# Moving two steps of a hand-ordered decoder kernel, feeding the feed-forward input in five steps to three products, and storing the result as three quarters and a quarter

## The chip, the cores and the metric

The kernel runs on all 8 cores of one Trainium2 chip, the same program on each with its own share of the data. No core waits for another. The metric is device time in microseconds of the slowest core, median of the runs.

## The reference, cut to what matters

One decoder layer over a prompt of 1024 tokens and over 8 short sequences of 8 new tokens each, with a cache of 4096 tokens. All of it is 32-bit floating point.

```python
def merge_branches(x, oa, ob, ga, gb, w_b_up, w_out, post_g):
    m = jax.nn.sigmoid(ga) * oa + jax.nn.sigmoid(gb) * (ob.astype(x.dtype) @ w_b_up)
    return x + rmsnorm(m @ w_out, post_g)

def swiglu_ffn(x, pre_g, w_gu, w_down, post_g):
    u = rmsnorm(x, pre_g) @ w_gu
    y = (jax.nn.silu(u[..., :FFN_HIDDEN]) * u[..., FFN_HIDDEN:]) @ w_down
    return x + rmsnorm(y, post_g)

qa, ka, va, qb, kb, vb, ga, gb = project(rmsnorm(xp, mix_pre_norm[l]), w_in[l], pos_p)
oa = diff_finish(diff_attn_prompt(qa, ka, va, lam), subln_w[l], lam_init, xp.dtype)
...                      # three dilated window groups from qb, kb, vb, combined by their denominators
xp = merge_branches(xp, oa, combine_groups(outs, lses), ga, gb, w_b_up[l], w_out[l], mix_post_norm[l])
xp = swiglu_ffn(xp, ffn_pre_norm[l], w_gu[l], w_down[l], ffn_post_norm[l])
```

The same is then done for the new tokens, whose differential attention reads the paged cache. `D_MODEL` is 1024, the hidden width of the feed-forward part 2816, a head component 64 wide.

## The kernel before, in words

Each core owns 128 prompt tokens and one of the 8 short sequences, 136 tokens (`OWN`). It computes keys and values of all 1024 prompt tokens, since its queries attend to them, and queries, gates, output projection and feed-forward part only for its own 136.

The first part, `prompt`, is a list of steps that `prompt_schedule()` writes out. A step is a triple of a kind and two numbers: `("k", 3, 1)` is the second of six key products of section 3, `("v", 3, 7)` the last of eight value tiles of section 3, `("d_score", n, 0)` and `("d_values", n, 0)` products of the new tokens with pages of the cache, `("exp", u, 0)`, `("combine", u, 0)`, `("turn_a", u, g)` and `("values", u, 0)` the softmax, its sums, the transposition of four blocks of probabilities and the product with the values for attention unit u. Sections 0 to 2 are the three window groups, sections 3 to 6 pairs of heads of the differential branch. Units 0 to 3 are the heads of the window groups; two of them are scored together by a step `pair`. Units 4 to 11 are the differential heads. The list is the same for TensorE, VectorE and ScalarE: every engine walks through it from the front and does its own share of each step, so the place of a step in the list is its place in the queue of each engine. `second_units_later`, the last pass but one over the list, moves single steps, and that is what the change extends.

Products (`k`, `v`, `d_score`, `d_values`, ...) alternate between two PSUM banks, `p_z0` and `p_z1`. ScalarE copies each out (L1286 for keys, L1307 for values), and TensorE starts a product only once the one two places before it has been copied. Turnings alternate in the same way between `p_t0` and `p_t1`, and ScalarE copies those of `turn_a` into `p_aT` (L1322). The product with the values (L1082) of a unit waits until all turnings of it are in `p_aT`.

A key or value product is three passes in reduced precision over a weight that has been split into a high and a low part. ScalarE makes the high part in four slices (`p_whi`, L1223), VectorE the low part (`p_wlo`, L1414). The split of the next weight runs while the last product of the current one is done, slice by slice as TensorE is through with them. In ScalarE's walk the four slices of the split stand at the head of the step that is that last product, before its copy.

The second part, `merge_and_ffn`, multiplies by weights from a ring of 8 buffers of 128x1024 numbers; SyncE loads the next unit (L1866) when the product that used the slot 8 units before has counted `s_y`. After the output projection TensorE computes the mean of squares (L1887, L1890), ScalarE takes the root, VectorE the reciprocal (L1998), and VectorE makes the feed-forward input `h2` from `y_gained` and `x_gained`, two operations for each pair of the 8 channel tiles (L2059, L2062). TensorE fills that time with 10 products that are not used (L1912). It then works on the first two feed-forward products side by side, pair by pair as `h2` comes (L1921), and on the remaining 42 one after the other (L1927). At the end VectorE scales and adds in two halves (L2031, L2034), and SyncE stores each half (L1869).

Instructions of fp32 products are counted twice in the records: eight steps of a 128x136 product are 16 records.

Of the kernel before, what the change touches and what calls it, by code (L numbers as in the profile page):

```python
# [14 lines left out]
ALU = mybir.AluOpType  # L15
# [8 lines left out]
P = 128  # L24
D = 1024
KT = D // P
# [3 lines left out]
OWN = P + DEC_T  # L30
# [4 lines left out]
AH, BH = 8, 4  # L35
# [174 lines left out]
def prompt_schedule():  # L210
# [148 lines left out]
    def second_units_later(steps):  # L359
# [18 lines left out]
        out.insert(out.index(("k", NG, 2)) + 1, first)  # L378
        return out
# [1406 lines left out]
def merge_and_ffn(nc, d, sb, ps, sem, keep, s_y_out, block):  # L1786
# [3 lines left out]
    with ctx:  # L1790
# [51 lines left out]
        QUARTERS = [slice(k, k + 2) for k in range(0, KT, 2)]  # L1842
        LEAD, IDLE = 2, 10
# [18 lines left out]
        @block.sync  # L1862
        def _(sp):
            for u in range(U_GATE + RING, N_UNITS):
                sp.wait_ge(s_y, used(u - RING))
                sp.dma_start(ring[slot_of(u)][:, :], d["w_own"][u, :, :]).then_inc(s_w[slot_of(u)], 16)  # L1866
            for j, half in enumerate(HALVES):
                sp.wait_ge(s_x1, 2 + j + 1)
                sp.dma_start(d["y"][:, half, :], x[:, half, :]).then_inc(s_y_out, 16)  # L1869

        @block.tensor
        def _(pe):
# [44 lines left out]
            for q, pair in enumerate(QUARTERS):  # L1917
                pe.wait_ge(s_h2, q + 1)
                for out, w in lead:
                    for k in range(pair.start, pair.stop):  # L1920
                        mm = nc.tensor.matmul(out, w[:, k * P:(k + 1) * P], h2[:, k, :], start=(k == 0), stop=(k == KT - 1))  # L1921
                    if q == len(QUARTERS) - 1:
                        mm.then_inc(s_y, 1)
# [69 lines left out]
        def _(dve):  # L1993
# [31 lines left out]
            def add_normed(i, outputs, then):  # L2025
# [3 lines left out]
                for j, half in enumerate(HALVES):  # L2029
                    r = rstd[i][:, :].unsqueeze(1).broadcast_to([P, KT // 2, OWN])  # L2030
# [4 lines left out]
                    then(j, half)  # L2035
# [21 lines left out]
            for half in QUARTERS:  # L2057
                r = rstd[0][:, :].unsqueeze(1).broadcast_to([P, 2, OWN])
                nc.vector.tensor_tensor(y_gained[:, half, :], y_gained[:, half, :], r, ALU.mult).then_inc(s_n, 1)  # L2059
                norms += 1  # L2060
                dve.wait_ge(s_n, norms)
                nc.vector.tensor_tensor(h2[:, half, :], y_gained[:, half, :], x_gained[:, half, :], ALU.add).then_inc(s_h2, 1)  # L2062
            add_normed(0, OUTS, lambda j, half: None)
# [21 lines left out]
            add_normed(2, OUTS + DOWNS, lambda j, half: None)  # L2085
# [156 lines left out]
```

## Time and profile before

| what | us |
|---|---|
| median of three runs (590.58 to 631.29) | 591.1 |
| the profiled execution, device time | 590.98 |
| its slowest core (core 3), first to last instruction | 589.2 |
| its other cores | 585.3 to 587.1 |
| TensorE busy on core 3 | 570.3 (97%) |
| ScalarE, VectorE, GpSimd busy on core 3 | 198.2, 273.0, 91.1 |
| TensorE idle between 100 and 440 us of the span, on waits over 0.2 us | 4.5 |

A span is the time of one core from its first to its last instruction; the profiled execution took 1.78 us more than the longest span. Rows of the profile are for core 3 unless another is named. The share of busy time hardly tells anything here, as TensorE is busy nearly throughout. What matters is which single waits interrupt it, and those stand in the list of waits and, in order of time, in the timeline.

### The profile page before, as it was taken

Reading aid. Unit: us, or ns where it says so; the run is one execution under the profiler, and the core shown is the slowest. Engines: PE = TensorE matmul, PEld = TensorE weight load, DVE = VectorE, ACT = ScalarE, POOL = GpSimd, SP = SyncE. Lnnn points to the kernel's source line nnn. Section 1 sums busy time; section 2 is a strip of 40 time slices with the busy share of each in tenths; the row PEclk is TensorE's granted clock in tenths of the full one; section 3 lists DMA queues with packets and bytes.
Section 4 is the critical chain, followed back from the end, with each engine's and each line's share of the span. In section 5 each row is a group of like instructions: output and inputs, shape, how many; then the busy total and the mean of one; then the engine's idle time right before and its main releaser. Section 6 shows DMA issues by size and latency. Waiting matters only on the chain.

```text
span 589.2 us, 11717 instructions; the slowest of 8 cores (585.3 to 589.2 us)
## 1 busy us (share of the span) xinstructions
PE 570.3 (97%) x4761; PEld 520.7 (88%) x4761; DVE 273.0 (46%) x700; ACT 198.2 (34%) x454; POOL 91.1 (15%) x116
## 2 busy tenths in 40 slices
PE   7899999899999999999999999999999999999994
PEld 7899989798897978988898888988889999999994
DVE  2686996504552345642574344654561722221002
ACT  3885334423423333342244333334344200001111
POOL 3800220211221333232122221000000000000000
PEclk8999999989999999999999999999999999999999
DMA  8999526642637748685645534069977688888970
GB/s 221 296 321 296 139 72 189 219 144 72 226 95 254 228 127 252 226 254 163 204 154 194 184 132 145 30 207 332 303 215 258 202 277 283 292 276 280 313 253 38
DMA packets 35221, 123.21 MB, mean 209 GB/s; under 512 B 6000, under 2 KB 10000, under 8 KB 32176
## 3 DMA queue, kind: packets, MB, share of 16 engines
q1 hardware_dynamic: 25344, 83.30, 42.8%
q0 software_dynamic: 9824, 39.17, 21.3%
q8 instruction: 38, 0.62, 0.4%
q14 instruction: 15, 0.12, 0.1%
HBM read 119.94 MB, written 7.96 MB: 217 GB/s over the span
## 4 chain that ended last, share of the span: by engine, by line
PE 90%; DMA 2%; ACT 2%; DVE 2%; POOL 2%; issue 1%; SPq 1%; ACTq 0%; DVEq 0%
PE p_z L1020 21%; PE p_z L1000 17%; PE m_b L1927 13%; PE m_b L1943 7%; PE p_z L1131 5%; PE p_z L990 4%; PE p_t L1082 4%; PE p_z L1118 3%; PE p_scores L1045 3%; PE m_b L1907 2%; DMA p_prob<-xT 2%; PE p_z L1099 2%; PE p_t L1073 2%; PE p_z L1014 1%; POOL xg L871 1%
## 5 line engine op out<-in xcount | busy, mean ns | idle before, releaser
L1020 PE MATMUL p_z<-p_whi,h_hi 128*128 128x256 f32 x328 | 95.4, 291 | 0.6 <-ACT p_val L1307 0.5
L1020 PE MATMUL p_z<-p_wlo,h_hi 128*128 128x256 f32 x328 | 92.1, 281 | 0.0
L1020 PE MATMUL p_z<-p_whi,h_lo 128*128 128x256 f32 x328 | 91.9, 280 | 0.0
L1927 PE MATMUL m_b<-m_h,ring 128*128 128x136 f32 x672 | 78.2, 279 | 0.0
L1927 PEld LDWEIGHTS m_b<-m_h,ring 128*128 128x128 f32 x672 | 78.0, 190 | 0.0
L1000 PE MATMUL p_z<-h_hi,p_whi 128*128 128x344 f32 (+1 forms) x224 | 73.5, 328 | 2.0 <-ACT p_kT L1286 2.0
L1000 PE MATMUL p_z<-h_lo,p_whi 128*128 128x344 f32 (+1 forms) x224 | 71.1, 317 | 0.0
L1000 PE MATMUL p_z<-h_hi,p_wlo 128*128 128x344 f32 (+1 forms) x224 | 71.0, 317 | 0.0
L1020 PEld LDWEIGHTS p_z<-p_whi,h_hi 128*128 128x128 f32 x328 | 61.8, 188 | 10.0 <-issue 6.2
L1020 PEld LDWEIGHTS p_z<-p_wlo,h_hi 128*128 128x128 f32 x328 | 61.8, 188 | 0.0
L1020 PEld LDWEIGHTS p_z<-p_whi,h_lo 128*128 128x128 f32 x328 | 61.7, 188 | 0.0
L902 POOL DMA_INDIRECT p_pages<-cache_k,p_rows x32 | 31.4, 981 | 142.7 <-PE p_z L1099 125.4
L1000 PEld LDWEIGHTS p_z<-h_hi,p_whi 128*128 128x128 f32 x224 | 42.7, 191 | 7.1 <-ACT p_kT L1286 3.7
L902 POOL DMA_INDIRECT p_pages<-cache_v,p_rows x32 | 30.5, 952 | 84.2 <-PE p_z L1118 46.6
L1000 PEld LDWEIGHTS p_z<-h_hi,p_wlo 128*128 128x128 f32 x224 | 42.7, 191 | 0.0
L1000 PEld LDWEIGHTS p_z<-h_lo,p_whi 128*128 128x128 f32 x224 | 42.6, 190 | 0.0
L1943 PE MATMUL m_b<-m_hid,ring 128*128 128x136 f32 x352 | 40.9, 279 | 0.0
L1943 PEld LDWEIGHTS m_b<-m_hid,ring 128*128 128x128 f32 x352 | 40.8, 190 | 0.0
L1286 ACT ACTIVATE p_kT<-p_z 128x344 f32<-128x344 f32 (+1 forms) x28 | 12.4, 444 | 60.2 <-PE p_z L1000 60.2
L1307 ACT ACTIVATE p_val<-p_z,p_rstd 128x256 f32<-128x256 f32 x37 | 17.4, 472 | 43.4 <-PE p_z L1020 43.4
L1414 DVE TENSOR_TENSOR p_wlo<-p_raw,p_whi 128x512 fp32r<-128x512 f32 x36 | 24.5, 690 | 12.6 <-ACT p_whi L1223 11.6
L1983 ACT ACTIVATE m_silu<-m_gate 128x136 f32<-128x136 f32 x22 | 7.0, 317 | 64.3 <-DVE m_gate L2071 64.2
(313 smaller groups left out, 914.4 us busy)
## 6 DMA issues: line engine op xcount, KB each, us to landing
ring<-w_own SPq DMA_DIRECT2D x90, 512.0 KB, 4.9
p_raw<-w_sections SPq DMA_DIRECT2D x13, 1024.0 KB
old_win_sample<-state_win POOLq DMA_DIRECT2D x8, 512.0 KB
p_kT<-w_sections SPq DMA_DIRECT2D x3, 1024.0 KB, 11.8
p_pages<-xT SPq DMA_DIRECT2D x4, 516.0 KB, 14.1
p_prob<-w_sections SPq DMA_DIRECT2D x2, 1024.0 KB, 6.9
p_pages<-w_sections SPq DMA_DIRECT2D x2, 1024.0 KB, 8.3
p_raw<-w_own SPq DMA_DIRECT2D x4, 512.0 KB, 4.0
```

The lines of the kernel that those rows point to most:

```text
L902: pool.indirect_dma_start(pages[l % RING_A][:, j, :], None, src[:, :], bass.IndirectOffsetOnAxis(rows[:, g:g + 1], 0)).then_inc(s_page[l % ...
L990: mm = nc.tensor.matmul(z[:, 0:OWN], raw(l)[:, k, i * P:(i + 1) * P], xg[:, k, 0:OWN], start=(k == 0), stop=(k == KT - 1))
L1000: mm = nc.tensor.matmul(z[:, 0:cols.stop - cols.start], a[:, k, half * P:(half + 1) * P], b[:, k, cols], start=(k == 0 and part_ == 0), st ...
L1020: mm = nc.tensor.matmul(z[:, 0:CW], a[:, k, tok], b[:, k, :], start=(k == 0 and part_ == 0), stop=(k == KT - 1 and part_ == 2))
L1045: mm = nc.tensor.matmul(scores[:, c, b * P:(b + 4) * P], qT[half, h, 0:P], key_tiles(NG + h // 2, h % 2, half, b, 4), start=True, stop=True)
L1082: mm = nc.tensor.matmul(t[:, 0, :], aT[:, b, :], val[buf][:, at, half * P:(half + 1) * P], start=(b == 0), stop=(b == blocks_of(n) - 1))
L1118: mm = nc.tensor.matmul(z[32 * q:32 * q + 32, 0:256], d_pT[:, b, 32 * q:32 * q + 32], v, start=(b == 0), stop=(b == blocks - 1))
L1131: mm = nc.tensor.matmul(z[:, 0:OWN], w[:, k * P:(k + 1) * P], h_own[:, k, 0:OWN], start=(k == 0), stop=(k == KT - 1))
L1307: nc.scalar.activation(val[buf][:, at, :], z[:, 0:CW], ACT.Copy, scale=rstd_of(tiles_of(n)[i])).then_inc(s_evac, 1)
L1414: nc.vector.tensor_tensor(w_lo[:, ks, :], raw(l)[:, ks, :], w_hi[:, ks, :].bitcast(F32), ALU.subtract).then_inc(s_wlo, 1)
L1927: mm = nc.tensor.matmul(out, w[:, k * P:(k + 1) * P], h2[:, k, :], start=(k == 0), stop=(k == KT - 1))
L1943: mm = nc.tensor.matmul(out, w[:, k * P:(k + 1) * P], hid[:, f, :], start=(f == 0), stop=(f == FB - 1))
```

## The change

Five edits. The step `("exp", 1, 0)` moves to behind `("k", 3, 1)`. The step `("turn_a", 3, 2)` moves to behind `("d_values", 3, 0)`, which stands ahead of `("v", 3, 7)`. `h2` is made in five steps of 1, 1, 2, 2 and 2 channel tiles. Three feed-forward products are done side by side, and 9 unused products are issued in place of 10. The last scaling, adding and storing is cut at six of eight tiles.

```diff
@@ second_units_later, at its end
         first = ("turn_a", 0, 0)
         out.remove(first)
         out.insert(out.index(("k", NG, 2)) + 1, first)
+        for step, ahead in ((("exp", 1, 0), ("k", NG, 1)), (("turn_a", BH - 1, 2), ("d_values", BH - 1, 0))):
+            out.remove(step)
+            out.insert(out.index(ahead) + 1, step)
         return out
@@ merge_and_ffn
-        QUARTERS = [slice(k, k + 2) for k in range(0, KT, 2)]
-        LEAD, IDLE = 2, 10
+        STEPS = [slice(0, 1), slice(1, 2)] + [slice(k, k + 2) for k in range(2, KT, 2)]
+        PARTS_OUT = (slice(0, 3 * KT // 4), slice(3 * KT // 4, KT))
+        LEAD, IDLE = 3, 9
@@ SyncE
-            for j, half in enumerate(HALVES):
+            for j, half in enumerate(PARTS_OUT):
                 sp.wait_ge(s_x1, 2 + j + 1)
                 sp.dma_start(d["y"][:, half, :], x[:, half, :]).then_inc(s_y_out, 16)
@@ TensorE
-            for q, pair in enumerate(QUARTERS):
+            for q, pair in enumerate(STEPS):
                 pe.wait_ge(s_h2, q + 1)
                 for out, w in lead:
                     for k in range(pair.start, pair.stop):
                         mm = nc.tensor.matmul(out, w[:, k * P:(k + 1) * P], h2[:, k, :], start=(k == 0), stop=(k == KT - 1))
-                    if q == len(QUARTERS) - 1:
+                    if q == len(STEPS) - 1:
                         mm.then_inc(s_y, 1)
@@ VectorE
-            def add_normed(i, outputs, then):
+            def add_normed(i, outputs, parts_of_sum):
...
-                for j, half in enumerate(HALVES):
-                    r = rstd[i][:, :].unsqueeze(1).broadcast_to([P, KT // 2, OWN])
+                for half in parts_of_sum:
+                    r = rstd[i][:, :].unsqueeze(1).broadcast_to([P, half.stop - half.start, OWN])
...
-            for half in QUARTERS:
-                r = rstd[0][:, :].unsqueeze(1).broadcast_to([P, 2, OWN])
-                nc.vector.tensor_tensor(y_gained[:, half, :], y_gained[:, half, :], r, ALU.mult).then_inc(s_n, 1)
+            for step in STEPS:
+                r = rstd[0][:, :].unsqueeze(1).broadcast_to([P, step.stop - step.start, OWN])
+                nc.vector.tensor_tensor(y_gained[:, step, :], y_gained[:, step, :], r, ALU.mult).then_inc(s_n, 1)
...
-            add_normed(0, OUTS, lambda j, half: None)
+            add_normed(0, OUTS, HALVES)
...
-            add_normed(2, OUTS + DOWNS, lambda j, half: None)
+            add_normed(2, OUTS + DOWNS, PARTS_OUT)
```

The three places where instructions move, first on ScalarE at the first pair of window heads. `p_kT1<-p_z0` copies the key product `("k", 3, 1)` out, `p_prob` and `p_oA` with `p_st0` and `p_st1` are the exponentials of units 0 and 1, `p_dprob1` that of the new tokens. Before:

```order
L1331 ACTIVATE p_prob,p_st0<-p_prob,p_st0 128x1024 [waits p_bias]
L1331 ACTIVATE p_oA,p_st0<-p_oA,p_st0 128x128
L1331 ACTIVATE p_prob,p_st1<-p_prob,p_st1 128x1024 [waits p_bias]
L1331 ACTIVATE p_oA,p_st1<-p_oA,p_st1 128x128
L1286 ACTIVATE p_kT1<-p_z0 128x344 [waits p_product]
L1350 ACTIVATE p_dst<-p_dmax,p_dst 128x1 [waits p_decode_bias]
L1354 ACTIVATE p_dprob1,p_dst<-p_z1,p_dst 128x256
```

and with the change (line numbers of the new file, 3 higher here):

```order
L1334 ACTIVATE p_prob,p_st0<-p_prob,p_st0 128x1024 [waits p_bias]
L1334 ACTIVATE p_oA,p_st0<-p_oA,p_st0 128x128
L1289 ACTIVATE p_kT1<-p_z0 128x344 [waits p_product]
L1334 ACTIVATE p_prob,p_st1<-p_prob,p_st1 128x1024 [waits p_bias]
L1334 ACTIVATE p_oA,p_st1<-p_oA,p_st1 128x128
L1353 ACTIVATE p_dst<-p_dmax,p_dst 128x1 [waits p_turned,p_decode_bias]
L1357 ACTIVATE p_dprob1,p_dst<-p_z1,p_dst 128x256
```

The key copy has moved ahead of the two instructions of unit 1; nothing moved on TensorE or VectorE.

Second, ScalarE at the last value tile of section 3. `p_aT<-p_t0 128x128` copies the turning `("turn_a", 3, 2)`, `p_val1<-p_z1` the value tile, `p_whi` are the four slices of the next weight's split. Before:

```order
L1322 ACTIVATE p_aT<-p_t1 128x512 [waits p_turned]
L1367 ACTIVATE p_dval<-p_z0 128x256 [waits p_decode_added,p_product]
L1223 ACTIVATE p_whi<-p_raw0 128x512 [waits p_w_slices_used,p_w_in0] x3
L1223 ACTIVATE p_whi<-p_raw0 128x512 [waits p_product,p_w_in0]
L1307 ACTIVATE p_val1<-p_z1,p_rstd 128x256 [waits p_product]
L1322 ACTIVATE p_aT<-p_t0 128x128 [waits p_turned]
L1286 ACTIVATE p_kT0<-p_z0 128x344 [waits p_turned,p_new_tokens_copied,p_scored,p_product]
```

and with the change:

```order
L1325 ACTIVATE p_aT<-p_t1 128x512 [waits p_turned]
L1370 ACTIVATE p_dval<-p_z0 128x256 [waits p_decode_added,p_product]
L1325 ACTIVATE p_aT<-p_t0 128x128 [waits p_turned]
L1226 ACTIVATE p_whi<-p_raw0 128x512 [waits p_w_slices_used,p_w_in0] x3
L1226 ACTIVATE p_whi<-p_raw0 128x512 [waits p_product,p_w_in0]
L1310 ACTIVATE p_val1<-p_z1,p_rstd 128x256 [waits p_product]
L1289 ACTIVATE p_kT0<-p_z0 128x344 [waits p_turned,p_new_tokens_copied,p_scored,p_product]
```

The copy of the turning has moved ahead of the split and of the value copy. On TensorE the one transposition moves in the same way, from behind the 24 products of the value tile to ahead of them.

Third, TensorE where the feed-forward part starts; `m_b4`, `m_b5` and `m_b0` are the PSUM banks of products side by side. Before, the first steps:

```order
L1912 MATMUL m_aside<-ones 128x128 x10
L1921 MATMUL m_b4<-m_h2,ring6 128x136 [waits s_ring_in7,m_evacuated_act,m_h2,s_ring_in6]
L1921 MATMUL m_b4<-m_h2,ring6 128x136
L1921 MATMUL m_b5<-m_h2,ring7 128x136 x2
L1921 MATMUL m_b4<-m_h2,ring6 128x136 [waits m_h2]
```

and with the change:

```order
L1916 MATMUL m_aside<-ones 128x128 x9
L1925 MATMUL m_b4<-m_h2,ring6 128x136 [waits m_evacuated_act,s_ring_in7,s_ring_in0,m_h2,s_ring_in6]
L1925 MATMUL m_b5<-m_h2,ring7 128x136
L1925 MATMUL m_b0<-m_h2,ring0 128x136
L1925 MATMUL m_b4<-m_h2,ring6 128x136 [waits m_h2]
```

The first wait for `h2` is now for one tile, and three products follow each tile. The wait for the third ring slot and its bank stands ahead of all of them.

## Rows read from the trace of the kernel before

**Rows 1.** The page, busy time of each engine (share of the span, instructions), core 3.

```profile
PE 570.3 (97%) x4761; PEld 520.7 (88%) x4761; DVE 273.0 (46%) x700; ACT 198.2 (34%) x454; POOL 91.1 (15%) x116
```

**Rows 2.** Spans and granted clock of the cores.

```profile
core 3: 589.2 us, clock 0.992
...
core 6: 587.1 us, clock 0.994
```

**Rows 3.** Waits of TensorE, core 3: total us, times, longest us.

```profile
PE p_z L1000 <- ACT p_kT L1286: 2.0, 1, 2.0
PE p_t L1082 <- ACT p_aT L1322: 1.5, 1, 1.5
```

**Rows 4.** Waits of TensorE from 100 to 440 us, core 6.

```profile
PE p_z L1000 <- ACT p_kT L1286: 1.7, 1, 1.7
PE p_t L1082 <- ACT p_aT L1322: 1.2, 1, 1.2
```

**Rows 5.** Timeline at unit 1: start us, duration us, instruction, [idle before, releaser].

```profile
114.88 1.07 PE L1099 MATMUL p_z<-p_pages,qsA 128*32 128x256 f32 x16
...
115.91 1.13 ACT L1331 ACTIVATE p_prob<-p_prob,p_st 128x1024 f32<-128x1024 f32 x1
...
117.42 0.43 ACT L1286 ACTIVATE p_kT<-p_z 128x344 f32<-128x344 f32 x1
...
117.91 0.43 PE L1000 MATMUL p_z<-h_hi,p_whi 128*128 128x344 f32 x1 [1.96 <-ACT p_kT L1286]
```

**Rows 6.** Stretches: busy PE, PEld, DVE, ACT, POOL, granted clock, DMA share, GB/s.

```profile
120.00:121.00 1.00, 1.00 (x5) 1.00 (x4) 0.00 (x0) 0.00 (x0) 0.00 (x0) 0.50 0.82 291
...
123.00:124.00 1.00, 1.00 (x11) 0.98 (x9) 0.00 (x0) 0.46 (x2) 0.00 (x0) 1.00 0.00 0
```

**Rows 7.** Chain of waits, two key products: start us, us, what.

```profile
117.91 5.61 PE p_z L1000 x24
...
125.96 3.96 PE p_z L1000 x24
```

**Rows 8.** Timeline at the last value tile of section 3.

```profile
179.73 1.35 ACT L1223 ACTIVATE p_whi<-p_raw 128x512 fp32r<-128x512 f32 x2 [0.56 <-PE p_z L1020]
...
180.39 3.03 DVE L1414 TENSOR_TENSOR p_wlo<-p_raw,p_whi 128x512 fp32r<-128x512 f32 x4 [0.57 <-ACT p_whi L1223]
...
181.60 0.27 PE L1073 MATMUL p_t<-ident,p_oA 128*128 128x128 f32 x1
...
182.60 0.46 ACT L1307 ACTIVATE p_val<-p_z,p_rstd 128x256 f32<-128x256 f32 x1
182.96 0.27 ACT L1322 ACTIVATE p_aT<-p_t 128x128 f32<-128x128 f32 x1
183.33 2.25 PE L1082 MATMUL p_t<-p_val,p_aT 128*128 128x128 f32 x18 [1.46 <-ACT p_aT L1322]
```

**Rows 9.** Timeline where the feed-forward part starts.

```profile
456.98 0.44 DVE L2059 TENSOR_TENSOR m_y_gained<-m_y_gained,m_rstd 128x272 f32<-128x272 f32 x1
457.45 0.44 DVE L2062 TENSOR_TENSOR m_h<-m_y_gained,m_x_gained 128x272 f32<-128x272 f32 x1
457.81 0.44 DVE L2059 TENSOR_TENSOR m_y_gained<-m_y_gained,m_rstd 128x272 f32<-128x272 f32 x1
458.04 3.94 PE L1921 MATMUL m_b<-m_h,ring 128*128 128x136 f32 x32 [0.32 <-DVE m_h L2062]
```

**Rows 10.** Loads of the ring (L1866).

```profile
DMA to landing us min/median/max: 3.5/4.8/6.5
```

**Rows 11.** Timeline at the end.

```profile
583.42 0.72 DVE L2031 TENSOR_TENSOR m_y<-m_y,m_rstd 128x544 f32<-128x544 f32 x1
...
584.93 1.73 SPq L1869 DMA_DIRECT2D y<-x_own  x2
```

**Rows 12.** DMA issues: count, KB each, median us to landing.

```profile
y<-x_own SPq DMA_DIRECT2D x2, 272.0 KB, 2.1
```

**Rows 13.** Stretch in which the last store moves its data.

```profile
587.10:588.00 0.90, 0.00 (x0) 0.00 (x0) 0.00 (x0) 0.00 (x0) 0.00 (x0) 0.50 0.83 310
```

More of the change, by code:

```diff
@@ L2034, in add_normed @@
                     nc.vector.tensor_tensor(x[:, half, :], x[:, half, :], y[:, half, :], ALU.add).then_inc(s_x1, 1)
-                    then(j, half)
             nc.vector.tensor_tensor(gain_of_both[:, :], gains[:, POST_MIX, :], gains[:, PRE_FFN, :], ALU.mult).then_inc(s_both, 1)
@@ L2056, in _ @@
             dve.wait_ge(s_yg, OUTS)
-            for half in QUARTERS:
-                r = rstd[0][:, :].unsqueeze(1).broadcast_to([P, 2, OWN])
-                nc.vector.tensor_tensor(y_gained[:, half, :], y_gained[:, half, :], r, ALU.mult).then_inc(s_n, 1)
+            for step in STEPS:
+                r = rstd[0][:, :].unsqueeze(1).broadcast_to([P, step.stop - step.start, OWN])
+                nc.vector.tensor_tensor(y_gained[:, step, :], y_gained[:, step, :], r, ALU.mult).then_inc(s_n, 1)
                 norms += 1
                 dve.wait_ge(s_n, norms)
-                nc.vector.tensor_tensor(h2[:, half, :], y_gained[:, half, :], x_gained[:, half, :], ALU.add).then_inc(s_h2, 1)
-            add_normed(0, OUTS, lambda j, half: None)
+                nc.vector.tensor_tensor(h2[:, step, :], y_gained[:, step, :], x_gained[:, step, :], ALU.add).then_inc(s_h2, 1)
+            add_normed(0, OUTS, HALVES)
             add_squares(1, OUTS + 2)
```

## The prediction

> **What bounds the kernel now.** I read the page first: TensorE is busy 97% of the span of core 3 [rows 1]. Time can come from two places alone, a wait of TensorE that goes, or the ends of the program, and I looked for TensorE's waits. Their list [rows 3] is short. Past the opening, two stand out, 2.0 us before a key product (L1000) and 1.5 us before a product with values (L1082), each once; core 6 has the same two at 1.7 and 1.2 us [rows 4]. The timeline shows what ends each [rows 5, 8]. At the start of the feed-forward part TensorE waits 0.32 us [rows 9], and after its last product the end is a chain on VectorE and the last store [rows 11]. Last, the spans: core 3 takes 589.2 us and decides; core 6 takes 587.1 us [rows 2]. The reason for most of that difference is in the granted clock: core 3 alone has a stretch at 0.50, the level of 1.2 GHz, around 120 us, and is back at 1.00 at 123 us [rows 6]. TensorE had stood idle for 1.96 us just before [rows 5].
>
> The sum is made against 590.98 us, the device time of the profiled execution, 1.78 us more than its longest span. The median of the runs, 591.1, is 0.1 us above it.
>
> **The change, part by part.**
>
> Edit 1, the exponential of unit 1 behind the key copy. TensorE's products of the new tokens (L1099) start at 114.88 and end at 115.95. The next key product needs bank `p_z0`, that is the key copy, which ScalarE begins only at 117.42, after the exponentials of units 0 and 1; TensorE goes on at 117.91, 0.49 us after the copy began [rows 5]. With the change the copy takes the place of unit 1's exponential, at 115.91, and the key product starts at 115.91 + 0.49 = 116.40. **Gain 1.51 us**, on every core that waits so; what is left is a wait of 0.45 us. Late next: unit 1's exponential, by the copy's 0.43 us. Behind it on ScalarE the exponential of the new tokens ends 0.1 us or so later, and TensorE asks for neither before the 3.8 us of the key product are over, so I cost that at nothing; were that cover gone, it would be 0.43 us. Bounds: nothing, if another release takes the copy's place, and 1.96 us, the whole idle time. I take 1.51, since both instants are rows.
>
> The clock on core 3. The key product after the wait takes 5.61 us there; one of the same shape at full clock takes 3.96 [rows 7]. The difference is 1.65 us. Seven of eight cores have the wait without the dip, so a wait of that length sometimes brings it on. With 0.45 us of idle time in place of 1.96 I expect none: **1.65 us on core 3**, bounds nothing and 1.65. "TensorE: Matmul & The Clock Gate" of the Trainium skill, Part 1, says that activity releases the throttle and that the idle state is the half clock. The trace agrees as far as the dip follows the longest idle time.
>
> Edit 2, the last turning of unit 3 ahead of the last value tile. Before, the single transposition is issued at 181.60, right behind the value tile, but ScalarE copies it only at 182.96, behind the fourth slice of the split and the value copy (182.60); TensorE starts the product with values at 183.33 [rows 8]. With the change the transposition is ahead of the value tile and delays it by the one slot of 0.11 us. Its copy, 0.27 us, falls into ScalarE's idle time of 0.56 us before the split [rows 8]. The product with values does not need the value copy of this section, so it starts at 181.60 + 0.11 = 181.71. **Gain 1.62 us on core 3**; on core 6, where the wait is 1.2, about 0.25 less, so 1.4 [rows 4, 8]. Late next is the low part of the split: VectorE ends its four slices at 183.42 [rows 8], and the next key product would start at 181.71 + 2.0 = 183.7. It asks for the first slice then and the fourth three quarters of the way through. Bounds: 1.3, if a slice is late after all, and 1.7. No DMA moves here; GpSimd's page loads and SyncE's weight load follow TensorE's counts and are issued as much earlier as TensorE is.
>
> Edit 3, the input in finer steps and three products. Operations of 544 columns take 0.72 to 0.73 us on VectorE and of 272 columns 0.44 [rows 9, 11], so a column costs 1.04 ns and an operation 0.16 us besides; one of 136 columns should take 0.30. Two operations of 272 follow each other at 0.47 and 0.36 us [rows 9], so the first tile of `h2` is made at 456.98 + 0.33 + 0.30 = 457.61, where the first pair was made at 457.89, and TensorE starts 0.15 us later: 457.76 in place of 458.04. **Gain 0.28 us.** It holds if TensorE never waits again. Its 32 records take 3.94 us with the last one's own 0.28 in it [rows 9], 0.118 us each, so a tile keeps three products busy for 6 records, 0.71 us. The second tile is due at 458.47 and released by 458.16 + 0.15 = 458.31; the first pair is due at 459.18 and released by 458.99 + 0.15 = 459.14, close to a tie; the next is due at 460.60 and released before 460.0. With two products side by side that first pair would be late by a third of a microsecond; the third product covers it. One unused product less ends them at 457.50, ahead of the first tile, so it costs nothing; with all ten they would end at 457.73. "VectorE: DVE Perf Modes" of the Trainium skill, section The TRN2 errata, says that small tiles pay the fixed latency each, and recommends 512 elements or more; the trace agrees, 0.16 us for each operation. By that rule the two added operations lose 0.32 us. They do, for VectorE, but its sum of squares is not asked for by TensorE until after the fourth product, so only the bound takes it: from -0.3 to +0.42, half of the pair's 0.83 us.
>
> Edit 3 also frees ring slots later. The three products end one after the other, 4 records apart, with the 48th record at about 463.4; the first two at 462.5 and 462.9, where they ended at 461.5 and 462.0. Their slots are reloaded 0.9 us later. A load lands 3.5 to 6.5 us after its issue [rows 10], and a slot is used again after 8 units of 16 records, 15.1 us. I cost it at nothing; the cover is over 7 us deep, and a slot later than that would stop TensorE by the whole excess.
>
> Edit 4, six and two tiles at the end. By the same law 816 columns take 1.01 us. The first store is issued at 583.42 + 1.04 + 1.01 + 0.03 = 585.49 instead of 584.93 [rows 11], the second at 586.33 as before, since VectorE's columns are the same. The second is half the size: at 310 GB/s [rows 13] it moves its 136 KB in 0.45 us in place of 0.90. But the first is now 408 KB, needs about 1.3 us from 586.3 on, and the second's data, ready to move at 587.1, stands behind it until 587.5: it ends at 588.0, where it ended at 588.0. **Gain 0.05 us**, bounds -0.1 and +0.45. "DMA: Bandwidth & Descriptors" of the Trainium skill gives about 2.0 us fixed and bytes over 436 GB/s for a DMA; by its formula the last store would gain 0.32 us and the sum would be 585.6. The row has 2.1 us for 272 KB [rows 12], less than the formula's 2.6.
>
> **Sum**, core 3: 1.51 + 1.65 + 1.62 + 0.28 + 0.05 = 5.11, so 589.2 - 5.1 = 584.1. Core 6: 1.51 + 1.4 + 0.28 + 0.05 = 3.24, so 583.9. The two meet, and the device time is 584.1 + 1.78 = **585.9 us**, 0.9% below the median.
>
> **The rivals.**
>
> A half-clock stretch stays, on core 3 or any other core. For it: it came on one core of eight for the same wait, so what decides it is not the wait alone. Against it: no other dip stands in the working part of any core, and the next longest idle time after the change is 0.5 us. Time: 585.9 + 1.65 = 587.5.
>
> One of the two waits comes back at the next step. For it: four engines walk through one list, and ScalarE is what TensorE waits for both times. Against it: no third wait of that size stands in either list [rows 3, 4]. If the wait of edit 2 moves to the split, or that of edit 1 to the next copy: 585.9 + 1.5 = 587.4.
>
> The change doesn't do what it says: the lead of three runs into the tie above and into the later sum of squares, so the feed-forward start loses 0.3 us. Time 586.5; hardly to be told apart.
>
> Slower than before: the ring becomes the bound. From 458 us to the last product TensorE uses 512 KB per 1.89 us, 277 GB/s; the loads follow its counts. If the cores, no longer held apart by the dip, were served less than that together, the ring would drain, and each per cent missing would add 1.2 us over these 123 us. TensorE begins to wait from a landing of 14.2 us on, and from 4.3% short, under 265 GB/s, the gain is used up; at 5% the time is 585.9 + 6.1 = 592.0. Against it: loads land in 3.5 to 6.5 us [rows 10]; this needs more than twice that.
>
> **How the numbers follow.** The forecast has 0.66; the clock dip 0.12; a returning wait 0.12; the lost feed-forward start 0.05; the ring 0.02; the rest, 0.03, is anything unseen in either direction. Low end: all upper bounds together would give 590.98 - (1.96 + 1.65 + 1.7 + 0.42 + 0.45) = 584.8; runs of the same kernel lie 0.5 us apart, so 584.5. High end: the dip or a returning wait, 587.5, with the same scatter, 588.0. Faster or slower by over 2%, which is 11.8 us and about what a measurement of this kernel can tell from no change: faster would take twice what all waits together hold, 0.01; slower a ring over 14% short, or something unseen as large, 0.02; within it 0.97.
>
> **What would show it.** Edit 1: ScalarE's key copy begins where unit 1's exponential did, and the idle time before L1003 (the old L1000) is 0.4 to 0.5 us. The clock: granted clock 1.00 from 30 us to the last product on all cores. Edit 2: no entry for the product with values in TensorE's waits. Edit 3: the first `h2` product starts 0.75 to 0.8 us after VectorE's first operation for it (before 1.06), and no wait inside. Edit 4: the last store lands 1.7 us or more after its issue. What would make it wrong: a wait of over 1 us anywhere behind these places, or slowest-core starts that differ by more than the gain.

## The result

The changed kernel takes 587.32 us, the median of its runs, where the kernel before takes 591.51: a ratio of 0.994, interval 0.992 to 0.997. That is a gain of about 4 us, inside the 2% that count as no change. The forecast was 585.9 us, range 584.5 to 588.0: the time is in the range, 1.4 us above the forecast, where the prediction's first rival had put it (587.5). The profiles of e1 to e4, and those of some cores in e8 and e11, show the granted clock at 0.81 in long stretches; of them only segments on cores at 1.00 are used, and no device times.

Spans and granted clock of the cores after:

```profile
core 0: 584.1 us, clock 0.993
...
core 2: 582.5 us, clock 0.994
core 3: 585.5 us, clock 0.991
...
core 6: 584.2 us, clock 0.991
```

Core 3 decides, as before [rows 2]. It lost 3.7 us where 5.1 were forecast; core 6 went from 587.1 to 584.2, 2.9 us where 3.2 were forecast. That core 6 is so close is luck: its opening was 0.95 us shorter than before and 0.47 us were saved ahead of the first product of the new tokens, neither by the edits, while a stretch at half clock cost it 1.58 us.

TensorE's waits on core 3 (total us, times, longest), the answer to [rows 3]:

```profile
PE p_t L943 <- POOL ones L860: 1.0, 1, 1.0
PE p_z L1023 <- ACT p_val L1310: 0.5, 3, 0.2
...
PE p_z L1003 <- ACT p_kT L1289: 0.4, 1, 0.4
PE p_z L993 <- ACT p_kT L1289: 0.3, 1, 0.3
PE m_b L1925 <- DVE m_h L2065: 0.3, 1, 0.3
```

The 2.0 us before the key product is 0.4, and the 1.5 us before the product with values (now L1085) has no entry. The timeline at unit 1, against [rows 5]:

```profile
117.16 0.43 ACT L1289 ACTIVATE p_kT<-p_z 128x344 f32<-128x344 f32 x1
...
117.50 1.14 ACT L1334 ACTIVATE p_prob<-p_prob,p_st 128x1024 f32<-128x1024 f32 x1
...
117.65 0.43 PE L1003 MATMUL p_z<-h_hi,p_whi 128*128 128x344 f32 x1 [0.41 <-ACT p_kT L1289]
```

The key copy stands ahead of unit 1's exponential, and TensorE goes on 0.49 us after the copy began, as before. At the last value tile, against [rows 8]:

```profile
179.77 0.28 PE L1023 MATMUL p_z<-p_wlo,h_hi 128*128 128x256 f32 x1
179.88 2.17 PE L1085 MATMUL p_t<-p_val,p_aT 128*128 128x128 f32 x18
...
181.81 0.40 PE L1003 MATMUL p_z<-h_hi,p_whi 128*128 128x344 f32 x1
```

The product with values follows with no idle time, and the next key product comes 1.93 us later, where the prediction had 2.0. But the granted clock has a stretch that was not there before (busy PE and instructions, granted clock, DMA share, GB/s; core 3, then core 6):

```profile
45.00:47.00 2.00, 2.00 (x20) 1.00 1.01 340
...
49.00:52.00 3.00, 3.00 (x16) 0.51 0.99 311
...
119.00:122.00 3.00, 3.00 (x23) 1.00 0.72 259
```

```profile
47.90:51.30 3.40, 3.40 (x18) 0.50 1.03 370
```

The one around 120 us is gone [rows 6]. One of 3.4 us at the 1.2 GHz level sits near 49 us on cores 3 and 6, and core 3 sets the time.

The places below were measured between two fixed instructions on every core. The figures are medians of the cores, in us. Most cores agree to 0.03 us where no clock stretch or late copy stands in the segment; in the last row they lie between 6.73 and 6.78 us before and between 6.63 and 6.81 after.

| from, to | before | after | forecast gain | gain |
|---|---|---|---|---|
| mean products, first product of the new tokens | 61.58 | 61.58 (63.13 with the clock stretch) | 0 | 0, or -1.55 |
| product of the new tokens, values of unit 2 | 57.99 (core 3: 59.77) | 56.49 (core 3: 56.69) | 1.51 (core 3: 3.16) | 1.50 (3.08) |
| values of unit 2, scores of unit 4 | 21.92 (core 3: 22.13) | 20.38 | 1.4 (core 3: 1.62) | 1.54 (1.75) |
| first unused product, first `h2` product | 2.71 | 2.43 | 0.28 | 0.28 |
| first `h2` product, first hidden product | 82.08 | 82.36 | 0 | -0.28 |
| last product, last landing | 6.76 | 6.72 (core 3: 6.63) | 0.05 | 0.04 (0.13) |

All other stretches are the same to 0.02 us, except the opening, whose length differs by some 2 us from core to core in either kernel.

### The profile page after: what moved, and what is told of

Its sections match the earlier page's. It is cut to its first block, busy times and chain, and to the rows that moved or that the text cites. A ratio compares the mean times of both kernels' runs of the same rounds, so it can differ in the third digit from the quotient of the medians.

```text
span 585.5 us, 11715 instructions; the slowest of 8 cores (582.5 to 585.5 us)
## 1 busy us (share of the span) xinstructions
PE 569.8 (97%) x4759; PEld 519.9 (89%) x4759; DVE 273.5 (47%) x702; ACT 197.7 (34%) x454; POOL 90.6 (15%) x116
## 4 chain that ended last, share of the span: by engine, by line
PE 90%; DMA 4%; ACT 2%; DVE 2%; SPq 1%; issue 1%; ACTq 0%; DVEq 0%
PE p_z L1023 21%; PE p_z L1003 18%; PE m_b L1931 13%; PE m_b L1947 7%; PE p_z L1134 5%; PE p_t L1085 4%; PE p_z L993 4%; DMA p_kT<-w_sections 4%; PE p_z L1121 3%; PE p_scores L1048 3%; PE m_b L1911 2%; PE p_z L1102 2%; PE p_t L1076 2%; PE p_z L1017 1%; PE m_b L1925 1%; SPq L791 1%
## 5 line engine op out<-in xcount | busy, mean ns | idle before, releaser
L1931 PE MATMUL m_b<-m_h,ring 128*128 128x136 f32 x656 | 76.3, 279 | 0.0
L1931 PEld LDWEIGHTS m_b<-m_h,ring 128*128 128x128 f32 x656 | 76.1, 190 | 0.0
```

## The experiments

What the experiments had to tell apart: whether each edit brings its own gain alone; what gives back edit 3's 0.28 us; and why a stretch at half clock appears near 49 us, where no edit touches anything.

**Each edit alone.** e1 is the kernel before with

```diff
+        out.remove(("exp", 1, 0)); out.insert(out.index(("k", NG, 1)) + 1, ("exp", 1, 0))
```

> The kernel before with the first edit alone: the exponential of unit 1 behind the key copy. Theory: the stretch from the first product with the cached pages (p_z<-p_pages,qsA) to the product with values of unit 2 gets 1.50 us shorter on every core without a dip in the granted clock, and nothing behind it gives any of it back; the wait before the key product falls from 1.7 to 2.0 us to about 0.2 to 0.5. Rival A (a wait comes back at the next step): less than 1 us of it is left at the product with values of unit 2. Rival B (the half-clock stretch hangs on this wait alone): no core shows a granted clock of 0.50 anywhere between 40 and 570 us, so the time falls by 1.5 to 3.1 us; if it hangs on something else, one or more of eight cores still show one, and the time of the slowest core falls by less than 1.5 us in some runs.

Measured: product of the new tokens to values of unit 2 56.5 us on cores 4 to 7 (the kernel before: 57.99), the next segment 21.93 as before. In TensorE's waits, core 4, the long one before the key product is gone, and the other one still stands:

```profile
PE p_t L1085 <- ACT p_aT L1325: 1.2, 1, 1.2
```

What is left before the key product on that core is an entry of 0.2 us. No core of e1 shows the half clock near 120 us, but three show a stretch of it near 50 us. So rival B of this run, that no stretch is left between 40 and 570 us, is out.

e2 is the kernel before with the other move only:

```diff
+        out.remove(("turn_a", BH-1, 2)); out.insert(out.index(("d_values", BH-1, 0)) + 1, ("turn_a", BH-1, 2))
```

> The kernel before with the second edit alone: the last turning of unit 3 ahead of the last value tile. Theory: the stretch from the product with values of unit 2 to the scores of unit 4 falls from 21.9 to 20.4 us on every core, 1.54 us, and the wait before the product with values of unit 3 is gone. Rival (the split of the next weight is late instead): a wait appears at the first key product of section 4 and the stretch falls by less than 1.3 us. The wait at unit 1 stays at 1.7 to 2.0 us.

Measured: values of unit 2 to scores of unit 4 20.38 us on all cores. Here the first wait stands and the second is gone (core 5):

```profile
PE p_z L1003 <- ACT p_kT L1289: 1.7, 1, 1.7
```

So edits 1 and 2 do not hang on each other, 1.50 and 1.54 us, and neither wait comes back further on.

e3 is the changed kernel without the two moves and with the stores in halves, e4 the changed kernel with edit 4 only:

```diff
-        PARTS_OUT = (slice(0, 3 * KT // 4), slice(3 * KT // 4, KT))   # e3
+        PARTS_OUT = HALVES                                            # e3
-        LEAD, IDLE = 3, 9                                             # e4, with STEPS in pairs
+        LEAD, IDLE = 2, 10                                            # e4
```

> The kernel before with the third edit alone: five steps of the feed-forward input, three products side by side, nine unused products. Theory (the sum of squares is late instead): TensorE starts on the feed-forward input 2.43 us after the first unused product in place of 2.71, and waits 0.27 us before the product with the squares (m_mean<-m_sq) that follows the fourth feed-forward product, so that the first product with m_hid comes at the same distance from the unused products as before, within 0.03 us: the edit is worth nothing by itself. Rival (what I forecast): 0.28 us are kept. Second rival (it depends on the other edits): the stretch changes by another amount than in the kernel with all edits.

> The kernel before with the fourth edit alone: the result stored as six and two channel tiles. Theory (the second store's data stand behind the larger first one): from the last TensorE product to the landing of the second store 6.6 us in place of 6.76, a gain of 0.1 to 0.15 us; both landings within 0.5 us of each other where they were 1.4 apart. Rival (the store pays for its own bytes alone): the second store lands 1.65 to 1.8 us after its issue and the gain is 0.3 to 0.45 us.

Measured: e3 has the 0.28 us at the first `h2` product (2.43 us) and a gap of 0.28 us from start to start before the product with the squares on its cores at full clock, 0.12 in the kernel before. e4 has 6.64 us from the last product to the last landing, 6.76 before. Over all profiled cores the median is 6.64 us on the 104 that have edit 4 and 6.76 us on the 40 that do not.

**What gives 0.28 us back.** In the changed kernel the sum of squares of the feed-forward input stands late in VectorE's queue (timeline, core 3):

```profile
459.19 0.72 DVE L2038 TENSOR_TENSOR x_own<-x_own,m_y 128x544 f32<-128x544 f32 x1
...
459.88 2.02 PE L1931 MATMUL m_b<-m_h,ring 128*128 128x136 f32 x16
459.95 0.66 ACT L1981 ACTIVATE m_sq<-x_own 128x544 f32<-128x544 f32 x1 [0.68 <-DVE x_own L2038]
460.64 1.20 DVE L2009 TENSOR_TENSOR m_sq<-m_sq 128x544 f32<-128x544 f32 x2 [0.72 <-ACT m_sq L1981]
461.89 0.53 PEld L1937 LDWEIGHTS m_mean<-m_sq,ones 128*128 128x128 f32 x4 [0.20 <-DVE m_sq L2009]
461.90 0.73 PE L1937 MATMUL m_mean<-m_sq,ones 128*128 128x136 f32 x4
```

TensorE's sixteen records of the fourth product run from 459.88, 0.115 apart, so the product with the squares was due at 461.73; its weight load waits for a fold of VectorE and it starts at 461.90. From start to start it comes 0.28 us after the record ahead of it and the next one 0.22 us after it, where 0.12 is the rule: the 0.28 us of the edit, to 0.01. The fold waits for ScalarE's square, and this for VectorE's sum, which stands behind the ten operations for `h2`, two more than before. In the kernel before, the same two places were:

```profile
463.90 1.20 DVE L2005 TENSOR_TENSOR m_sq<-m_sq 128x544 f32<-128x544 f32 x2 [0.72 <-ACT m_sq L1977]
...
465.53 0.63 PE L1933 MATMUL m_mean<-m_sq,ones 128*128 128x136 f32 x4
```

The folds ended at 465.10, 0.43 us ahead of the product. Of this 0.37 us could be used up, since in the changed kernel 0.06 us pass from the end of the folds (461.84) to the product (461.90). Counted from VectorE's first operation for `h2`, the product is now due after 8.27 us in place of 8.55, and the folds end after 8.38 in place of 8.12. That takes 0.28 + 0.26 = 0.54 us, 0.17 more than there was, and the product is 0.17 us late. e5 has fewer, e6 splits the tail of the chain, e8 does both, e7 takes the third product away:

```diff
-        STEPS = [slice(0, 1), slice(1, 2)] + [slice(k, k + 2) for k in range(2, KT, 2)]
+        STEPS = [slice(0, 1), slice(1, 2), slice(2, 4), slice(4, KT)]     # e5, e8
-            for j, half in enumerate(HALVES):                             # ScalarE's squares
+            for j, half in enumerate(PARTS_OUT):                          # e6, e8
-            add_normed(0, OUTS, HALVES)
+            add_normed(0, OUTS, PARTS_OUT)                                # e6, e8
-        LEAD, IDLE = 3, 9
+        LEAD, IDLE = 2, 9                                                 # e7
```

> The changed kernel with the feed-forward input in four steps of 1, 1, 2 and 4 channel tiles in place of five. Theory (the sum of squares, at the end of VectorE's chain, sets the gain of the third edit): two VectorE operations less bring that sum 0.32 us earlier, the wait of 0.27 us before the product with the squares goes, and the first product with m_hid comes 0.25 to 0.28 us sooner after the first unused product than in the changed kernel (84.79 us there, so 84.5); the last step of four tiles is released within 0.1 us of being asked for. Rival (the gap is a cost of the product itself, not a wait): it stays at 0.27 us.

> The changed kernel with x normed, added and squared in six and two tiles in place of four and four ahead of the sum of squares. Theory: ScalarE's last squaring covers 272 columns in place of 544 and is 0.27 us shorter, so the sum comes that much sooner and the wait before the product with the squares falls from 0.27 us to nearly nothing; the distance to the first m_hid product falls by 0.2 to 0.27 us. Rival (VectorE's first fold waits for something else): no change. On a core with a granted clock of 0.81 in that stretch the product is asked for later and no wait shows in either kernel.

> The changed kernel with two products side by side in place of three, the five steps kept. Theory: TensorE starts at the same distance, waits 0.3 to 0.35 us for the first pair of tiles, and then waits that much less before the product with the squares: the distance from the first unused product to the first m_hid product is the changed kernel's within 0.1 us, so the third product was worth nothing while the sum of squares is late. Rival (what I wrote of it): that distance is 0.3 us longer.

> Steps of 1, 1, 2 and 4 tiles and the finer squares together. Theory: one of them is enough, the distance from the first unused product to the first m_hid product is that of the kernel with steps of 1, 1, 2 and 4 within 0.03 us. Rival (both parts carry): it falls by 0.1 us more. The half-clock stretches around 49 us come on some of the eight cores as in all kernels so far with the narrow mean products (20 of 48 cores seen), none around 120 us (0 of 16 with the key copy ahead, 6 of 32 without).

(The traces have the stretch near 49 us on 19 of those 48 cores.)

Measured, first `h2` product to first hidden product: e5 82.10, e6 82.13, e8 82.08, e7 82.47 (changed kernel 82.36, before 82.08). In e5 the squares are in time:

```profile
458.24 2.02 PE L1931 MATMUL m_b<-m_h,ring 128*128 128x136 f32 x16
458.74 1.20 DVE L2009 TENSOR_TENSOR m_sq<-m_sq 128x544 f32<-128x544 f32 x2 [0.72 <-ACT m_sq L1981]
...
460.09 0.64 PE L1937 MATMUL m_mean<-m_sq,ones 128*128 128x136 f32 x4
460.57 1.67 PE L1931 MATMUL m_b<-m_h,ring 128*128 128x136 f32 x13
```

From the sixteen records to the squares it is 1.85 us (2.02 after), and from there to the next product 0.48 (0.56 after). So the late folds of VectorE took the gain back, and two operations fewer keep 0.26 of it. e8 has both cures and hardly more than either, so one is enough. e7 shows what the third product covers: the 32 records of the lead take 4.33 us in place of the 3.94 of [rows 9], and the squares are then in time, since TensorE is late itself. The third product is worth 0.11 us here, where the prediction had a third of a microsecond:

```profile
450.99 4.33 PE L1925 MATMUL m_b<-m_h,ring 128*128 128x136 f32 x32 [0.26 <-DVE m_h L2065]
```

**The half clock near 49 us.** What stands ahead of it on core 6, with no idle time of TensorE:

```profile
44.45 1.84 PE L968 MATMUL p_t<-ones,p_val 128*128 128x2 f32 x16
46.22 0.24 PE L972 MATMUL p_t<-ones,p_val 128*32 128x2 f32 x8
46.40 0.39 PE L1003 MATMUL p_z<-h_hi,p_whi 128*128 128x264 f32 x1
...
47.98 0.42 PE L1003 MATMUL p_z<-h_hi,p_whi 128*128 128x264 f32 x1
```

For 1.9 us TensorE runs products of two columns, nearly as long as the idle time before the dip of [rows 5, 6]. Theory A: such products are to the clock what idleness is. Theory B: the stretch is chance and has nothing to do with them. e9 makes them 56 columns wide in the changed kernel, e10 is e9 with the edits of e8, and c1 and c2 are the changed kernel again. e11 tests the older dip: the kernel before with a longer wait at unit 1.

```diff
-                        nc.tensor.matmul(mean[:, 2 * b:2 * b + 2], total[:, b * P:(b + 1) * P], keep["ones"][:, 0:2],
+                        nc.tensor.matmul(mean[:, WIDE * b:WIDE * b + WIDE], total[:, b * P:(b + 1) * P],
+                                         keep["ones"][:, 0:WIDE],       # e9, e10: WIDE = 56; likewise the second loop
+                    for c in range(16 if (n, i) == (NG, 1) else 0):    # e11, ahead of the key copy
+                        nc.scalar.activation(spare[:, c:c + 1], keep["eps"][:, :], ACT.Copy)
```

> The changed kernel as it is, for the comparison on one chip. Every theory: about 4 us below the kernel before in the median of its undisturbed runs (587.3 against 591.5), the four segments as in its first profile: first cached-page product to values of unit 2 56.5 us, values to scores of unit 4 20.4, first product with h2 to first hidden product 82.36, last product to the last landing 6.6. Half-clock stretch at 48 to 51 us on about a third of the cores (26 of 80 so far), none at 120 us.

> The changed kernel with the 24 products that sum the squares of the inputs written 56 columns wide and not 2 (same weights, same sums, each repeated). Theory A, that these narrow products, in which the array is nearly unused, bring the half-clock stretch at 48 to 51 us: 0 of 8 cores show it (26 of 80 did), the segment from the mean products to the first cached-page product is 61.6 us on all of them, and the runs are 0.5 to 1.5 us below the changed kernel, as the slowest core carries no such stretch. Theory B, that this stretch hangs on when the chip looks and not on the width: 2 to 4 of 8 cores still show it and the time is that of the changed kernel. A product of 128 columns takes what one of 2 does there (0.115 us), so the 16 records should still take 1.8 to 2.0 us.

> The changed kernel with three edits: the wide mean products, the input of h2 in steps of 1, 1, 2 and 4 tiles, and the squares of both engines in halves and quarters of the quarters that VectorE hands over (four parts). Expected: first product with h2 to first hidden product 82.08 us (82.36 in the changed kernel), no gap over 0.12 us before the product with the squares, and with theory A no half-clock stretch at 49 us: together 0.3 to 1.8 us below the changed kernel. Theory B: 0.28 us below it.

> The kernel before with sixteen short ScalarE activations of a spare tile ahead of the key copy of unit 1, so that TensorE waits there for 4 to 5 us in place of 2.0. Theory A, that an idle TensorE sets the half clock and a longer idle time makes it surer: the stretch at about 120 us on at least 6 of 8 cores (6 of 32 cores with the 2.0 us wait, 0 of 48 without it), and the segment from the first cached-page product to the values of unit 2 longer by the added wait and by 1.5 us more. Theory B, that idle time is not the cause: 1 or 2 cores of 8, as with the short wait, and the segment longer by the added wait alone on the others.

Two things in these expectations are off: the traces show the stretch on 25 of those 80 cores, and e10 cuts the squares into six and two tiles, as e8 does, not into four parts.

Measured: c1 shows the stretch near 49 us on 3 of 8 cores, e9 and e10 on none of 16. e9 has a median of 586.33 us (ratio to the kernel before 0.993, interval 0.991 to 0.995), e10 586.25 (0.992, 0.990 to 0.994). In e9 the segment from the mean products is 61.69 us, 0.11 longer than with narrow ones. e10 has 61.68 and 82.08 us where expected, but its cores 4 and 5 took 63.42 and 65.23 us in the first segment; core 5 shows why (TensorE, then three stretches):

```profile
88.39 1.49 PE L1018 MATMUL p_z<-p_kT,xg 128*32 128x256 f32 x16 [1.95 <-ACT p_qT L1280]
```

```profile
83.00:86.00 3.00, 3.00 (x28) 1.00 0.74 270
88.90:92.30 3.40, 3.40 (x23) 0.50 0.91 236
93.00:96.00 3.00, 3.00 (x28) 1.00 0.59 206
```

A wait of 1.95 us on a copy by ScalarE, and right behind it the half clock. This wait, 0.9 to 2.0 us, also came in e10 on core 4, in e6 on cores 4, 5 and 7, and in e14 and c2 on core 3; the first profiles of the two kernels have no more than 0.24 us there.

In e11 the wait at unit 1 is 3.2 to 3.4 us, not 4 to 5, on the four cores at a granted clock of 1.00, and all four show the stretch; on the four at 0.81 it is 2.5 us, and three show it. In the kernel before, e2, e3 and e4, 22 cores have the wait of 1.7 to 2.0 us, 6 of them with the stretch, and ten at a lower clock have one of 1.0 us, none with it. In the kernels that have edit 1, 103 of 104 cores have a wait of 0.6 us at most and none the stretch. The 104th is core 3 of e14: VectorE began its first operation on the scores there at 111.93 us, 1.5 us later than on the other cores, and edit 1 gained nothing on this core. It shows no half clock.

```profile
117.23 0.42 PE L1004 MATMUL p_z<-h_hi,p_whi 128*128 128x344 f32 x1 [1.70 <-ACT p_kT L1290]
```

On core 0 of e11:

```profile
118.94 0.42 PE L1001 MATMUL p_z<-h_hi,p_whi 128*128 128x344 f32 x1 [3.22 <-ACT p_kT L1289]
```

```profile
120.00:123.00 3.00, 3.00 (x12) 0.50 0.43 165
```

The segment is 61.03 us there, 3.04 more than before: 1.5 of added wait and 1.5 of the half clock. Longer idle time at this place brings the stretch on more often, and without it there is none: that idle time brings this one on is shown.

Near 49 us the matter stood at 0 of 16 cores with wide products against 11 of 64 with narrow ones, which could be chance. (The profiles of e1 to e4, on another chip and with the granted clock at 0.81 until about 49 us, have it on 17 of 32 cores and are left out of these counts.) e12 and e13 ask it hard: the changed kernel, and e9, with the eight products issued four times over.

```diff
-                    for b in range(NT):
+                    for b in list(range(NT)) * 4:
```

> The changed kernel with the eight mean products of the input tiles issued four times over, each two columns wide (64 records in place of 16, so about 7.4 us of them in place of 1.84, with no wait between). Theory A, that TensorE at nearly no columns is to the clock as an idle TensorE: a half-clock stretch at 48 to 56 us on at least 6 of 8 cores, and the segment from the mean products to the first cached-page product 61.6 + 5.5 us, with 1.5 us more where the stretch is. Theory B, that the stretch has nothing to do with these products: 0 to 3 of 8 cores, and 67.1 us on the others.

> As the last, but each product 56 columns wide: the same count, order and times of about 0.115 us a record. Theory A: 0 or 1 of 8 cores with a half-clock stretch between 45 and 60 us, segment about 67.2 us on the rest. Theory B: the same share as with the narrow ones.

> The wide mean products once more, for eight more cores: theory A 0 or 1 of 8 cores with the stretch at 48 to 51 us and 61.7 us for the segment; theory B 1 to 3.

> The changed kernel a third time, for eight more cores: both theories 1 to 3 of 8 cores with the stretch at 48 to 51 us (5 of 16 in its two profiles), 0 at 120 us, and the four segments 56.5, 20.4, 82.36 and 6.6 us as before.

Measured, with 64 records in each. The narrow ones on core 0, as a tile and in stretches:

```profile
L968 PE MATMUL p_t<-ones,p_val x64: 165/251/354, 45.8 to 54.6; 128*128 128x2 f32 x64
```

```profile
46.00:50.00 4.00, 4.00 (x38) 1.00 0.83 258
51.00:55.00 4.00, 4.00 (x27) 0.50 0.97 294
55.00:58.00 3.00, 3.00 (x21) 0.50 0.81 329
58.00:62.00 4.00, 4.00 (x25) 0.63 0.01 2
```

The wide ones, same core:

```profile
L969 PE MATMUL p_t<-ones,p_val x64: 210/275/275, 44.2 to 51.2; 128*128 128x56 f32 x64
```

```profile
46.00:50.00 4.00, 4.00 (x38) 1.00 0.99 358
51.00:55.00 4.00, 4.00 (x40) 1.00 0.98 317
55.00:58.00 3.00, 3.00 (x28) 1.00 0.19 66
```

Eight of eight cores fell to half clock with the narrow products, none of eight with the wide ones, and the segment is 71.6 us against 67.1. In the first two stretches TensorE is busy throughout in both and the DMA share is alike, and the wide products take the same slots; theory B is out for 64 records. The loss is 4.5 us, not the 1.5 us that I had expected: the half clock sets in while the narrow products run and lasts 10.2 us on six cores and 13.7 on two, until some microseconds after they are over. e14 has 0 of 8 cores as theory A said; c2 has 0 of 8 too, where both theories had 1 to 3. That makes 11 of 72 cores with the kernel's own narrow products of 1.9 us and 0 of 24 with wide ones. That width is also the cause in this short form rests on these counts and on e12 against e13; the counts alone would not show it.

## Why the prediction missed by 1.4 us

**The clock, the step that failed.** "With 0.45 us of idle time in place of 1.96 I expect none" was right for the place it spoke of and wrong for the core: the sum had no dip at all on the slowest core. Core 3 got rid of its 1.65 us and, by chance on the same core, lost 1.55 us near 49 us, behind two-column products that I had not looked at. Without the two stretches core 3 would take 584.0 us and core 6 582.6, and core 0 would be the slowest at 584.1, 1.4 us below 585.5: the miss is this stretch. On core 3 itself what edit 3 lost and what the other places gained besides nearly cancel, as the sum below shows. e9, which has none near 49 us, has a median 1.0 us below the changed kernel's. The kernel before is exposed to it in the same way, and its profile happened to show none. "Against it: no other dip stands in the working part of any core" took one execution as evidence about a place that dips on 11 of 72 cores. With eight cores and the slowest deciding, some core seems to have such a stretch in most executions: in the six runs behind the median the slowest core has a mean granted clock of 0.988 to 0.992, most others 0.993 to 0.996. The forecast's sign, a granted clock of 1.00 from 30 us to the last product on all cores, failed on cores 3 and 6. The rival had the right price (587.5) and too small a chance, 0.12. "TensorE: Matmul & The Clock Gate" of the Trainium skill, Part 1, has activity as what releases the throttle. e11 agrees, as the clock fell behind idle time. e12 adds a case in which the PE row stood at 100% and the clock fell all the same.

**Edit 3, the second step that failed.** The 0.28 us at the start is there to the hundredth: the first `h2` product (454.24) comes 0.78 us after VectorE's first operation for it (453.46), 0.75 to 0.8 forecast. But the condition "It holds if TensorE never waits again" did not hold. "its sum of squares is not asked for by TensorE until after the fourth product, so only the bound takes it": I named the place and gave it no number. The number was in the trace of the kernel before: 0.43 us between the last fold and the product with the squares. The edit asks for 0.28 us of it by starting TensorE earlier, and for 0.32 by two more operations (0.26 measured). What came out is 0.17 us of wait and 0.10 us more for the second record behind it, so the edit is worth 0. That lies inside the bounds of -0.3 and +0.42, above the rival's loss of 0.3.

**Edit 1** gained 1.50 us, forecast 1.51; the wait left is 0.41 us on core 3, forecast 0.45, and 0.21 to 0.22 us on the others. The exponential behind the copy cost nothing, as said. **Edit 2** gained 1.54 and, on core 3, 1.75 us, forecast 1.4 and 1.62. Of the 0.13 us more, 0.075 is the product's own first record: behind idle time its second record came 0.184 us later, without it 0.109. The rest I have not traced. No slice of the split was late. **Edit 4** gained 0.13 us on core 3 and 0.04 in the median of the cores, forecast 0.05 (0.12 over all profiles): 816 columns take 1.01 us as worked out,

```profile
579.88 1.01 DVE L2035 TENSOR_TENSOR m_y<-m_y,m_rstd 128x816 f32<-128x816 f32 x1
580.93 1.01 DVE L2038 TENSOR_TENSOR x_own<-x_own,m_y 128x816 f32<-128x816 f32 x1
...
581.96 1.16 SPq L1873 DMA_DIRECT2D y<-x_own  x2
```

and the two landings are 0.38 us apart (1.4 before), the second behind the first as described. The ring never made TensorE wait.

The sum for core 3, from the forecast's 584.1: +1.55 for the new stretch, +0.28 for the squares, -0.08 for the end, -0.13 for edit 2, +0.08 for the segment of edit 1, -0.30 ahead of the first product of the new tokens, most of it a wait of 0.24 us at 88.43 us of the kernel before that did not recur, +0.05 for the opening: 585.55, measured 585.5.

**What stays open.** Why ScalarE begins two of its copies near 88 us up to 3.7 us after its last work, on 7 cores in the profiles of e6, e10, e14 and c2. The core then waits 0.9 to 2.0 us, and two of the seven, with the longest waits, fell to half clock besides; a run of 589.1 us was one of these. No row shows an operand that was late. On core 3 of e14 VectorE and ScalarE came late once more at unit 1, as told above. Nor is it shown what decides, for 1.9 us of idle or narrow work, which cores fall.

## What to carry over

Look for stretches of narrow products as for idle time: 64 records of two columns took the clock down on all eight cores, though TensorE was never idle. In this kernel 56 columns cost 0.11 us more for twelve products, and no core of 24 showed the stretch. Where an edit splits the operations of an engine to start its consumer earlier, walk that engine's queue on to the next thing the consumer asks of it, and read there how much time is to spare: 0.43 us was, 0.54 was taken. And one profile of eight cores is eight draws of the clock: a stretch at half clock is priced on the slowest core as the rate at which it comes, not as its absence in one execution.

The lowest median of several runs is that of e10, 586.25 us: 0.28 us less in the feed-forward part than the changed kernel, and no stretch near 49 us. Against the changed kernel's 587.3 that is a microsecond, within the scatter of the runs of either; a single run of the changed kernel (c2) took 586.06 us.

## What the hardware showed that was not expected

A TensorE busy 100% of the time by the profile fell to a granted clock of 0.50 on 8 of 8 cores while 64 records of two columns ran, and stayed there beyond their end (58 to 62 us: 0.63 on average); with 56 columns it stayed at 1.00 in records that take the same 0.115 us at full clock. At unit 1 an idle time of 3.2 to 3.4 us was followed by the half clock on 4 of 4 cores, one of 2.5 us on 3 of 4, one of 1.7 to 2.0 us on 6 of 23, one of 1.0 us on 0 of 10. Each short stretch lasted 3.4 us and cost 1.5 to 1.6 us. Behind idle time it began 0.3 to 1.3 us after TensorE was busy again (on core 0 of e11 work goes on at 118.94 and the half clock starts at 120.0), so that the work behind the idle time pays. Core 1 of e11 is the exception: there it began 1.1 us ahead of the work and lasted 6.8 us.
